# Opening loads reordered, expert weights in 8 KB runs, and linear attention placed between its projection's chunks

**Profile.** One profiled execution on the slowest core, in us unless ns is written; L12 is line 12 of the kernel. 1 busy time (PEld: TensorE's weight loads), 2 busy tenths in 40 slices (PEclk: granted clock), 3 DMA queues, 4 the chain that ended last, 5 costly groups with the idle time before them and its releaser, 6 DMA issues.

```text
span 1210.6 us, 12943 instructions
## 1 busy us (share of the span) xinstructions
PE 1039.0 (86%) x5342; PEld 670.0 (55%) x5342; DVE 264.2 (22%) x531; ACT 195.8 (16%) x402; POOL 33.4 (3%) x34
## 2 busy tenths in 40 slices
PE   0799999774479879999999789977897999999985
PEld 0477776543357664444444358855885544444433
DVE  0335000565510250000000030037045200000003
ACT  0310111434210132000000030131103210000002
POOL 5000100210000000000000000000000000000000
PEclk9789999987879969999999989977597899999997
DMA  9769999301046717999999924421132499999990
GB/s 306 285 235 339 357 347 337 128 1 35 5 161 249 282 35 282 404 404 405 405 405 405 379 93 149 144 99 70 39 124 115 177 403 403 403 403 403 404 352 35
DMA packets 132865, 302.84 MB, mean 250 GB/s; under 512 B 5261, under 2 KB 40855, under 8 KB 126551
## 3 DMA queue, kind: packets, MB, share of 16 engines
q1 hardware_dynamic: 124576, 294.67, 65.3%
q10 hardware_dynamic: 7479, 6.74, 1.7%
q0 software_dynamic: 768, 0.83, 0.4%
HBM read 298.81 MB, written 3.41 MB: 250 GB/s over the span
## 4 chain that ended last, share of the span: by engine, by line
PE 73%; DMA 12%; DVE 8%; ACT 3%; issue 2%; POOL 1%; ACTq 0%; POOLq 0%; DVEq 0%; SPq 0%
PE ps L275 71%; DMA ring<-in_w_up_exp_dram 9%; PE ps L439 3%; DMA xtok<-in_x_sample_dram 2%; ACT wide L1049 1%; POOL xpad L428 1%; DVE rstd L1214 1%; DVE tiny L1343 1%; DMA ring<-in_w_ada_dram 1%; ACTq L927 0%; DVE wide L1509 0%; DVE wide L1507 0%; DVE zs L1317 0%; DVE wide L1368 0%; ACT L967 0%
## 5 line engine op out<-in xcount | busy, mean ns | idle before, releaser
L275 PE MATMUL ps<-ring,wide 128*64 128x512 f32 x768 | 230.0, 595 | 16.8 <-DMA ring<-in_w_up_exp_dram 15.3
L275 PE MATMUL ps<-hT,ring 128*128 128x256 f32 x640 | 144.9, 386 | 0.0
L275 PEld LDWEIGHTS ps<-ring,wide 128*64 128x64 f32 x768 | 71.6, 137 | 123.2 <-issue 121.3
L275 PEld LDWEIGHTS ps<-hT,ring 128*128 128x128 f32 x640 | 122.3, 193 | 27.9 <-issue 11.3
L275 PE MATMUL ps<-wide 128*128 (+4 forms) x512 | 87.5, 344 | 7.6 <-DVE wide L1303 3.3
L275 PEld LDWEIGHTS ps<-wide 128*128 128x128 f32 (+1 forms) x512 | 74.6, 194 | 16.9 <-DVE wide L1303 4.1
L275 PEld LDWEIGHTS ps<-wide,xtok 128*128 128x128 f32 x512 | 62.7, 204 | 17.3 <-issue 11.4
L275 PE MATMUL ps<-wide,xtok 128*128 (+1 forms) x512 | 65.8, 290 | 5.1 <-DVE wide L1509 5.1
L1529 DVE TENSOR_TENSOR wide<-wide,ps 128x512 f32<-128x512 f32 x16 | 11.0, 687 | 233.4 <-PE ps L275 233.4
L275 PE MATMUL ps<-xpad,wide 128*64 128x512 f32 x128 | 57.7, 593 | 1.6 <-DMA ring<-in_w_up_exp_dram 1.6
L275 PE MATMUL ps<-zs,wide 128*64 128x512 f32 x128 | 58.4, 598 | 0.0
(11 more groups left out here) (251 smaller groups left out, 1054.0 us busy)
## 6 DMA issues: line engine op xcount, KB each, us to landing
ring<-in_w_up_exp_dram SPq DMA_DIRECT2D x56, 1024.0 KB, 13.8
ring<-in_w_ada_dram SPq DMA_DIRECT2D x48, 1024.0 KB, 8.1
ring<-in_w_gate_exp_dram SPq DMA_DIRECT2D x24, 1024.0 KB, 13.8
ring<-in_w_in_even_dram SPq DMA_DIRECT2D x16, 1024.0 KB, 6.0
xbc<-in_w_gate_exp_dram SPq DMA_DIRECT2D x16, 1024.0 KB, 13.6
qT<-in_w_gate_exp_dram SPq DMA_DIRECT2D x16, 1024.0 KB, 15.4
ring<-in_w_down_exp_dram SPq DMA_DIRECT2D x16, 1024.0 KB, 13.8
zs<-in_w_down_exp_dram SPq DMA_DIRECT2D x16, 1024.0 KB, 13.8
```

The costliest lines, as they stand in the source:

```text
L275: return pe.matmul(out, lhsT, rhs, start=first, stop=last, skip_group_check=shared)
```

**Timings so far.**

| | us |
|---|---|
| median of 3 runs | 1210.39 (1208.24 to 1213.44) |
| profiled execution | 1212.59 |
| its span, first to last instruction | 1210.6 |
| TensorE busy | 1039.0 (86%) |
| VectorE busy | 264.2 (22%) |
| ScalarE busy | 195.8 (16%) |
| GpSimd busy | 33.4 (3%) |
| bytes moved by DMA | 302.84 MB, mean 250 GB/s |
| mean granted TensorE clock | 0.917 |

**Reference program.**

```
xc, xl = x_prompt, x_sample
for i in range(2):
    mc = adaln_params(c_ctx[None, :], w_ada[i], b_ada[i])      # silu(cond) @ w + b: shift, scale, gate, twice
    ml = adaln_params(c, w_ada[i], b_ada[i])
    hc = rms_norm(xc, norm_mix_w[i]) * (1 + mc[1]) + mc[0]     # hl likewise
    oc, ol = the layer's mixer
    xc = xc + mc[2] * oc                                       # xl likewise
    xc = xc + mc[5] * hier_moe(modulate(xc, norm_ffn_w[i], mc[3], mc[4]), ...)

def gla_scan(q, k, v, g, s0):            # chunks of C = 64 tokens; forward, and backward on flipped tokens
    cs = cumsum(g over the chunk)
    q_t, k_t = q * exp(cs), k * exp(-cs)
    att = where(causal, q_t @ k_t.T, 0)
    chunk_kv = (k * exp(cs[-1] - cs)).T @ v
    s_next = exp(cs[-1]) * s_prev + chunk_kv
    return att @ v + q_t @ s_prev, s_final

def gla_layer(h, w_in, w_gk2_f, b_gk_f, ..., norm_w, w_out, s0_f, s0_b):
    q, k, v, r, lr_f, lr_b = split(h @ w_in)
    g_f = log_sigmoid(lr_f @ w_gk2_f + b_gk_f) / 16            # g_b likewise
    y = rms_norm(y_f + flip(y_b), norm_w) * silu(r)
    return y @ w_out, s_f, s_b

def hier_moe(...):
    act = silu(t @ w_gate) * (t @ w_up) * combine              # per expert: 1024 -> 512
    return sum over experts of act @ w_down                    # 512 -> 1024
```

**Change tried.**

**Opening.** SP's queue now starts with x, three constants (identity, ones, `MEAN_D`) and three row loads; seven row loads stay on ScalarE's queue. The other constants are loaded by ScalarE after projection chunk 1, the scan's states after chunk 3. POOL issues seven of its loads after TensorE's sixth chunk and the others after two copies of projections. TensorE runs `norm(0)` between `ada` steps 3 and 4, and the `wdt` matmuls after the first projection chunk instead of ahead of it.

**Norms.** VectorE multiplies a tile by the reciprocal root once for both groups; then VectorE scales and shifts the prompt's columns in one instruction while ScalarE does the same for the sample's.

**Odd layer.** The chunks come in the order k, v, q, r, through two banks (1 and 2). The attention's parts stand between them: `gates` after chunk 0, `decays` after 2, `rests` after 3, `combos` after 6, 7 and 8, `scores` after 9, `by_token` after 10. The output is computed with tokens on the partitions, its squares are summed by ScalarE, and 16 transposes (`by_feature`) bring it back to features. VectorE weighs `zs` by the norm's weights as the chunks arrive. The two gates' low-rank parts are one pass of 48 columns.

**Experts.** Rows of the weights are dealt to partitions as `(p k)`, so a chunk is one run of 8 KB per partition. `xtok` and `HACT` are written with matching strides. The copies' sizes stay.

```diff
             def expert_of(l, e, c):
                 if c < 4:
-                    w = A[("w_gate_exp", "w_up_exp")[c // 2]][l].rearrange("e (k p) f -> p e k f", p=P)
-                    return w[:, bass.ds(e, 1), 4 * (c % 2):4 * (c % 2) + 4, :].rearrange("p a k f -> p (a k) f")
-                w = A["w_down_exp"][l].rearrange("e (j k p) d -> p e j k d", p=P, k=2)
+                    w = A[("w_gate_exp", "w_up_exp")[c // 2]][l].rearrange("e (p k) f -> p e k f", p=P)
+                    return w[:, bass.ds(e, 1), 4 * (c % 2):4 * (c % 2) + 4, :].rearrange("p a k f -> p (a k f)")
+                w = A["w_down_exp"][l].rearrange("e (p j k) d -> p e j k d", p=P, k=2)
...
+            sp.dma_start(xtok[:, 0, :], A["x_prompt"][0]).then_inc(S("x_in"), 16)
+            sp.dma_start(xtok[:, 1, :], A["x_sample"][0]).then_inc(S("x_in"), 16)
+            sp.dma_start(cst[:, IDENT:MEAN_D + 1, :], A["consts"][:, IDENT:MEAN_D + 1, :]).then_inc(S("ident_in"), 16)
+            for lo, src in ROWS[:3]:
+                sp.dma_start(rows[lo % P:lo % P + src.shape[0], lo // P, :], src).then_inc(S("rows_in"), 16)
             for n in range(KT):
                 ada(n)
...
+            pool.wait_ge(S("slot_used"), 6)
+            load(wdt[:, :, :], w_in[0][:, 2560:2592].rearrange("(k p) n -> p k n", p=P), "small_in")
...
+            pool.wait_ge(S("proj_free"), 2)
...
-            pe.wait_ge(S("consts_in"), 16)
-            norm(0)
             for n in range(KT):
+                if n == 4:
+                    norm(0)
                 ada(n)
...
+                if i == 0:
+                    for k in range(KT):
+                        step(unit(k))
                     ada_done(0)
                 for k in range(KT):
...
-                    for s in range(NS):
-                        last = stt(hT[:, k, tk(s)], xT[:, k, tk(s)], mods[:, l, c + 8 + k, s:s + 1], rstd[:, 0, tk(s)], ALU.mult, ALU.mult)
+                    if i:
+                        unit(k).then_inc(S("h_scaled"), 1)
+                        dve.wait_ge(S("h_scaled"), i * KT + k + 1)
+                    ts(hT[:, k, tk(0)], hT[:, k, tk(0)], mods[:, l, c + 8 + k, 0:1], mods[:, l, c + k, 0:1], ALU.mult, ALU.add).then_inc(S("h_ready"), 1)
...
+            def odd():
+                for k in range(KT):
+                    wait_h(2, k)
+                    last = mm(pe, ps[0:48, 0, 0:T], wlr[:, k, :], hT[:, k, :], k == 0, k == KT - 1)
+                last.then_inc(S("lr_raw"), 1)
+                for j in range(len(IN[1])):
+                    pe.wait_ge(S("proj_free"), len(IN[0]) + j - 1)
+                    project(pos_in(1, j), 1 + j % 2, j < 6)
+                    if j == 0:
+                        gates()
+                    elif j == 2:
+                        decays()
+                    elif j == 3:
+                        rests()
+                    elif 6 <= j <= 8:
+                        combos(2 * (j - 6))
+                    elif j == 9:
+                        scores()
+                    elif j == 10:
+                        by_token()
+                by_feature()
                 out_project(1, lambda t: yatt[:, t, :])
...
+            def combos(n0):
+                pe.wait_ge(S("kdec"), 4)
...
+                for h in range(GH):
+                    for n in (n0, n0 + 1):
...
-            tt(HACT, SIL, ps[:, 3, :], ALU.mult).then_inc(S("hact"), 1)
+            tt(by_down(HACT), in_down(SIL), in_down(ps[:, 3, :]), ALU.mult).then_inc(S("hact"), 1)
```

More of the change, by code:

```diff
@@ L134, in build @@
         wdt = sb("wdt", [P, KT, 32])
[L135 removed]
+        wlr = sb("wlr", [P, KT, 48])
         wr = sb("wr", [P, 2, KT, 20])
@@ L480, in project @@
                     for k in range(KT):
+                        if i is not None and m == 0:
+                            wait_h(i, k)
                         if by_token:
```

456 lines of the change are left out of this document (244 added, 212 removed).

**Effect.** The kernel now needs 8.0% less time.

| | before | after |
|---|---|---|
| median, us | 1211.16 (1208.24 to 1213.44, 4 runs) | 1114.57 (1112.27 to 1116.12, 4 runs) |
| ratio | 1 | 0.9202, 95% interval 0.9175 to 0.923 |
| profiled execution, us | 1212.59, span 1210.6 | 1112.27, span 1110.5 |
| mean granted clock | 0.917 | 0.945 |
| DMA packets | 132865 | 75537 |

What follows compares the result with a forecast made beforehand. TensorE bounds the even projections and first three expert pairs, DMA the later pairs; odd-layer TensorE waits on VectorE and ScalarE. Gains 20 + 57 + 12 = 89 from 1212.6 give 1123.6; median forecast 1122, range 1100 to 1146.

Steps and rivals of the forecast that it cites:

- The opening: Start of the kernel up to the even projections' cadence: reordered loads and work let it resume earlier, 20 us gained.
- so I take half, end at 45.7: Opening: the first projection, starting at 32, runs at half clock, 13.7 us for its 16 matmuls instead of 7.17.
- Less 1 for the displaced 2 MB: Opening: displaced loads cost 1 us, falling where the DMA moves 345 of some 400 GB/s.
- The scan: Even layer's state scan and attention: a chain of small steps that the change leaves alone, 0 us.
- The odd layer: Odd layer up to its output projection, which starts at 826.8 instead of 883.35: 57 us gained.
- The slack of 1.5 us at the decays: Odd layer: gate logarithms ready at 734.8, before chunk 2 ends at 736.3; the smallest slack, 1.5 us.
- rival (c): Odd layer: chains late or halves run one after another, 14 us lost, 1136 us; chance 15%.
- The experts: Both expert stages: 8 KB runs raise the DMA rate from 404 to 415 GB/s, 12 us gained for two layers.
- rival (a): Expert stages become TensorE-bound, 11 us more gained, 1111 us; some 23 for both layers; chance 14%.
- just above the second: Experts: 415 GB/s chosen above the second of two bracketing mixtures, 412 from 6 to 8 us; the first was 400.
- The strided writes: Expert stages: writes of `htok` and `HACT` keep some 0.6 and 0.7 us; if doubled, about 2 us in all.
- The norms: Norm steps: 0.75 us per k with waits, against 0.66 before; no gain, within 1 us per norm.

Runs made afterwards that it cites:

- spread kernel: Changed kernel with the displaced loads held further apart: constants behind projection chunk 8, states behind 11 and 14, GpSimd's later loads behind the fourth projection copy; 1111.54 us.
- displaced_loads_first: Changed kernel with x still first, but the displaced constants, states and GpSimd's small loads issued at the start; 1123.6 us.
- the fastest kernel: Spread kernel with `HACT` written in order and turned with a stride, plus 10, 10 and 8 unread 128x512 matmuls in the even attention's three pauses; 1102.79 us.

**Why the prediction was right, and where it was not.**

**The opening** (forecast 20, measured 23.4). The loads, the eighth step and the start of the projection came within 1.5 us of their times. Two terms were mis-sized, on opposite sides. "so I take half, end at 45.7": the step that failed is the assumption that the clock of the earlier trace rows would stay for the whole first projection; it was back at 1.00 by 37 us, which gave 7 us. "Less 1 for the displaced 2 MB": it was 4.9. I had compared bytes with free rate (345 of some 400 GB/s), but in the window from 60 to 100 us the same full engines moved only 362 GB/s. What the displaced loads, GpSimd's above all, do to the rate of the others is the term that was missing: two chunks came 0.67 and 2.29 us late. The spread kernel shows that this can be avoided, although its rate from 60 to 100 us is lower still (336 GB/s), and `displaced_loads_first` that it can be worse.

**The scan** (forecast 0, measured 2.4). No instruction of it changed. It is the granted clock, whose half level fell on other pieces. This is a scatter of some 5 us that my forecast could not resolve, and in the spread kernel it ate most of what the spreading of the loads had won.

**The odd layer** (forecast 57, measured 56.8). The sum stood on the right structure, but its terms met partly by chance. The gates cost 1.99 for four, not 3.6, as if their two groups of 17 rows ran side by side as well (no run tests the gates alone); the combinations 6.0 (5.1 to 9) and the outputs by token 9.9 instead of 8.8. Behind the last chunk it took 3.0 us, not 4.2. The slack of 1.5 us at the decays was there: VectorE had the last of the gates at 698.0 and chunk 2 ended at 699.2, 1.2 us. No chain came late, so the chance of 15% for rival (c) did not fall due. The experiments put 33 us of the term down to the hanging.

**The experts** (forecast 12, measured 19.4). Here the mechanism of the forecast was wrong. I said DMA-bound at 415 GB/s with stops of 12 us left; it is TensorE-bound with pairs of 28.41, which is rival (a), to which I had given 14%. That the total still fell near the forecast is luck: the two limits lie close together. I had also misread: the 14.18 and 13.87 us of its DMA pieces are the time that the chunks travelled, not stops. TensorE waited 8.5 us in the whole of layer 0, at most 1.8 at a time, and the gain of 9.9 is mostly these. The step that failed is the one that took 415, "just above the second" bracket, the 412 of a 2 us window beside small loads. The earlier trace rows bounded the rate from one side only, by mixtures. That the small loads had pulled the 412 down is likely, not shown: in the spread kernel 0.65 MB of GpSimd's loads took the rate to 293 for 20 us. Even so the DMA doesn't quite keep up: a pair is 12.58 million bytes in 28.41 us, which asks for 443 GB/s, and 425 come; what covers it is the lead of the first pair, which reached to the end of the stage. The two limits nearly meet, and that is why 416 GB/s cost only 2.1 and 2.2 us of waits. The gain stayed below the 23 of rival (a) because I had taken 24.8 us for the interval of the final pair (28.4 - 3.6). It is 26.50 (643.22 - 616.72 above): behind the last of the 24.26 us of matmuls the product and its turns stand bare, 0.40 + 1.04 + 0.14 + 0.63 us in the chain of after. That is 1.7 us in each layer. The Trainium skill (DMA: Bandwidth & Descriptors, Where 436 GB/s comes from) sets 435 GB/s as the ceiling of the fabric. 425 was measured, so the trace agrees with that figure better than with my bracket. The same section says that loads from the chip's main memory are held to about 358 GB/s; 404 and 425 over 180 and 200 us do not agree with that, and here the measurement decides.

**The strided writes** (forecast: same size). Wrong in size, right in weight. `htok` took 1095 ns instead of 597 and `HACT` 1052 instead of 687, for 128x512 with 512 bytes between neighbouring elements. I had named "if they doubled, about 2 us in all"; they nearly doubled and cost 0.7 us where `HACT` is exposed, the rest lies under TensorE's work.

**The norms** (forecast 0). The pace was 0.715 us per k (0.75 forecast). The ends of the terms differed, `tensor_scalar` over 128 columns took 0.35 us (0.28), ScalarE's scale by partition 0.49, and it cost nothing. The 2.2 us lost between the odd output projection and layer 1's experts were not forecast; the gather there took 6.41 us, and in the fastest kernel 3.84 for the same 16 matmuls, so the clock alone can make that much.

Together: +7.4 from the experts, +3.4 from the opening, +2.4 from the scan, -2.2 from the router, which is the 11 us by which 100.1 exceeds 89. The forecast of the median, 1122, stood 7 above 1114.57 rather than 11, because the medians lie closer together than the profiled pair.

**What to carry to other kernels.**

A rate read from a short window in which small loads travel is a lower bound of what large ones reach alone; where two engines' limits lie within a few per cent, work out both ends, and for how many rounds the lead lasts. Hang a chain of small steps between pieces of the work that bounds the kernel, and take the pieces' own busy time as its price; what it saved is only seen by taking the hanging away and leaving the rest. A DMA piece in the chain of waits is a load's travel, not the engine's idle time; read that from the waits. Loads that are moved out of a bottleneck should go apart from each other, as in the spread kernel. A gain in front of a stage with many short pauses may be given back to the clock; work that fills the pauses and ends before the data come can keep it, and if it ends later it costs more than it saves.

**What the runs showed of the hardware that I had not expected.**

- The rate into SBUF with full engines by run length: 403 to 404 GB/s for 2 and 4 KB mixed, 416 for 4 KB, 425 for 8 KB. Between the last two TensorE's waits for chunks go from 4.3 us in the two layers to none.
- 16 loads of GpSimd with 0.65 MB in all, beside 1 MB chunks, held the rate at 293 GB/s over 20 us at a busy share of 1.02; with all displaced loads at the start it was 296, against 405 without them.
- Writes with 512 bytes between neighbouring elements: ScalarE 597 to 1095 ns, VectorE 687 to 1052 ns for 128x512. TensorE's turns with a stride of 16 bytes: no change (312 and 313 ns).
- Eight matmuls of 256 columns with 64 rows, alternately on the two halves of the rows, took 2.00 us, against 2.96 with four and four in series. Four gates of 512 columns with 17 rows on two groups of rows took 1.99.
- Identical work of 133 to 138 us length, by where the half clock falls; with 28 matmuls in its pauses that nobody reads, 130.
- A granted clock of 0.50 for 36 us (840 to 876 of the kernel before), 27.55 us of them matmuls without a gap, of 64 and 128 columns.
